# DeltaNet recurrence: a decayed product, two silus, two scalings and a gate take other places

### What does this kernel compute?

```python
conv = silu(sum(ext[:, i:i + t] * w_conv[i] for i in range(4)))
q, k, v = split(conv)                    # q, k normed per head
def step(S, (qi, ki, vi, gi, bi)):       # one chunk
    G = cumsum(gi); decay = exp(where(causal, G_i - G_j, -inf))
    A = eye + where(strict, (ki @ ki.T) * decay * bi, 0)
    vb = vi * bi; kb = ki * (bi * exp(G))
    sol = triangular_solve(A, [vb, kb])
    u = sol_v - sol_k @ S
    qk = (qi @ ki.T) * decay
    o = (qi * exp(G)) @ S + qk @ u
    kw = ki * exp(g_last - G)
    return S * exp(g_last) + kw.T @ u, o
o = rmsnorm(o, w_gnorm) * silu(z)
```

### What was edited?

VectorE: the decayed q k product leaves its place behind the lower triangle's product and stands behind the last merge; the silu of the k columns moves from behind the last merge to ahead of that merge's masked copy; the silu of the v columns moves from the end of the pass into the next pass, behind its first masked product. GpSimd: the two scalings that make vb and kbg are gone, the operands and the first level come ahead of z's gate. ScalarE: makes vb and kbg in eight activations with a scale per head, between two tanh of the convolution.

```diff
--- before.py
+++ after.py
@@ -798,11 +798,8 @@
             if t:
                 pool.wait_ge(qk_done, t)
             pool.tensor_tensor(dtu[:], dt[:], matrix(upper[:]), ALU.mult).then_inc(dtu_ready, 1)
-            pool.wait_ge(kb_ready, t + 1)
             if t >= 2:
                 pool.wait_ge(s_ps, t - 1)
-            pool.tensor_tensor(vb[:, par], qkv[:, par, 2, :].rearrange("p (h j) -> p h j", h=H), per_head(beta_v, t), ALU.mult).then_inc(vb_ready, 1)
-            pool.tensor_tensor(kbg[:, par], kb[:], columns(eg), ALU.mult).then_inc(kbg_ready, 1)
             pool.wait_ge(egl_ready, t + 1)
             pool.tensor_tensor(kw[:, par], qkv[:, par, 1, :].rearrange("p (h j) -> p h j", h=H), columns(egl), ALU.mult).then_inc(kw_ready, 1)
             pool.wait_ge(turned_ready, 3 * t + 2)
@@ -813,11 +810,11 @@
                 key_times_beta(t + 1)
             if there(t + 2):
                 pool.wait_ge(conv_ready, 3 * (t + 3))
-            if there(t):
-                gate_z(t)
             if there(t + 1):
                 operands(t + 1)
                 first_level(t + 1)
+            if there(t):
+                gate_z(t)
 
     def gdn_act(act):
         ch = Chain(act, asteps, 0)
@@ -922,6 +919,19 @@
             for i, (dst, b) in enumerate(((kT, KT_PS), (qT, QT_PS), (kbT, KBT_PS))):
                 act.wait_ge(turned_ps, 3 * t + i + 1)
                 act.activation(dst[:], bank(b), ACT.Copy).then_inc(turned_ready, 1)
+
+        def value_operands(t):
+            act.wait_ge(qkv_ready, 3 * (t + 1))
+            if t >= 2:
+                act.wait_ge(s_ps, t - 1)
+            for h in range(H):
+                last = act.activation(vb[:, t % 2, h, :], qkv[:, t % 2, 2, h * P:(h + 1) * P], ACT.Copy, scale=beta_v[:, t, h:h + 1])
+            last.then_inc(vb_ready, 1)
+            act.wait_ge(kb_ready, t + 1)
+            ch.sync()
+            for h in range(H):
+                last = act.activation(kbg[:, t % 2, h, :], kb[:, h, :], ACT.Copy, scale=eg[:, h:h + 1])
+            last.then_inc(kbg_ready, 1)
 
         def first_tap(t, g):
             if g == 0:
@@ -973,6 +983,9 @@
                 square_o(t - 1)
             if conv:
                 tanh_conv(t + 2, 1)
+            if prep:
+                value_operands(t + 1)
+            if conv:
                 square_qk(t + 2)
                 tanh_conv(t + 2, 2)
 
@@ -1066,6 +1079,8 @@
             dve.wait_ge(kk_ps, t + 1)
             dve.wait_ge(d_ready, t + 1)
             v.tensor_tensor(LT[:, t % 2], bank(KK_PS), dt[:], ALU.mult).then_inc(lt_ready, 1)
+
+        def decayed_qk(t):
             dve.wait_ge(dtu_ready, t + 1)
             v.tensor_tensor(qkT[:, t % 2], bank(QK_PS), dtu[:], ALU.mult).then_inc(qk_done, 1)
 
@@ -1127,6 +1142,8 @@
             norms = prep or there(t - 2)
             if n >= 1:
                 masked(t, 1)
+            if prep:
+                silu(t + 1, 2)
             if norms:
                 norm_begun(t + 1)
             if n >= 1:
@@ -1171,18 +1188,18 @@
                 merged(t, 5)
             if prep:
                 lower(t + 1)
+            if conv:
+                silu(t + 2, 1)
             if n >= 6:
                 masked(t, 6)
             if prep:
                 first_level(t + 1)
             if n >= 6:
                 merged(t, 6)
-            if conv:
-                silu(t + 2, 1)
+            if prep:
+                decayed_qk(t + 1)
             if out:
                 out_scaled(t - 1)
-            if conv:
-                silu(t + 2, 2)
             if t == -2:
                 constants()
             if t == TILES:
```

### What does the profiler show before the change?

The page is one execution under the profiler, slowest core; times in us unless marked ns, Lnnn a source line. Parts: engine busy times, 40 slices in busy tenths (PEclk is TensorE's granted clock), DMA queues, the critical chain, the costliest instruction groups (busy, mean ns, idle before and its releaser), DMA issues. The chain is left out here.

```text
span 2126.7 us, 23555 instructions
## 1 busy us (share of the span) xinstructions
PE 1631.9 (77%) x8809; PEld 818.7 (38%) x8809; DVE 1277.5 (60%) x2217; ACT 440.6 (21%) x1178; POOL 685.5 (32%) x571
## 2 busy tenths in 40 slices
PE   3699978897989955767675167888984499999980
PEld 2344334232323302656565134445542233333330
DVE  3999889888888854767764553566755111111117
ACT  2200000000000014545452012333330011111111
POOL 1146546554555632242431000000001243434413
PEclk9799965998989956888887567999996699999995
DMA  8688999999999994011100642010000899999857
GB/s 299 212 292 307 417 418 411 421 421 421 419 422 422 421 402 178 22 48 32 31 17 21 194 164 101 35 42 33 25 35 33 359 354 397 409 422 393 320 155 276
DMA packets 132104, 521.04 MB, mean 245 GB/s; under 512 B 27500, under 2 KB 49324, under 8 KB 88191
## 3 DMA queue, kind: packets, MB, share of 16 engines
q0 software_dynamic: 63792, 416.02, 48.6%
q1 hardware_dynamic: 67942, 103.46, 14.2%
q10 hardware_dynamic: 256, 0.07, 0.0%
HBM read 551.46 MB, written 52.89 MB: 284 GB/s over the span
## 5 line engine op out<-in xcount | busy, mean ns | idle before, releaser
L477 DVE TENSOR_TENSOR ram<-ram 128x2048 f32<-128x2048 f32 x128 | 293.1, 2290 | 74.9 <-DMA ram<-in_cache_k,pd_pages 71.5
L574 PE MATMUL ps<-ram 128*128 128x512 f32 (+1 forms) x768 | 311.3, 559 | 0.0
L484 DVE TENSOR_REDUCE ram<-ram 128x32 f32<-128x2048 f32 x128 | 291.5, 2278 | 0.0
L340 POOL DMA_INDIRECT ram<-in_cache_k,pd_pages x128 | 166.5, 1301 | 306.9 <-DVE ram L484 282.2
L347 POOL DMA_INDIRECT ram<-in_cache_v,pd_pages x128 | 209.8, 1639 | 102.9 <-PE ps L586 47.6
L586 PE MATMUL ps<-ram 128*32 128x512 f32 x1024 | 168.7, 751 | 95.6 <-DMA ram<-in_cache_v,pd_pages 88.4
L574 PEld LDWEIGHTS ps<-ram 128*128 128x128 f32 x768 | 149.0, 217 | 174.9 <-issue 174.9
L572 PE MATMUL ps<-ram 128*128 128x512 f32 x384 | 178.7, 620 | 0.0
L1725 POOL DMA_DIRECT2D scr_hn<-am_hn x9 | 6.1, 676 | 473.7 <-DVE am_hn L1856 473.7
L2329 PE MATMUL ps<-arena,ex_xT 128*64 128x512 f32 x704 | 155.9, 596 | 0.0
L399 ACT ACTIVATE ram<-ps 128x512 f32<-128x512 f32 (+1 forms) x75 | 41.0, 546 | 548.1 <-PE ps L574 332.7
(11 more groups left out here) (396 smaller groups left out, 2453.9 us busy)
## 6 DMA issues: line engine op xcount, KB each, us to landing
scr_ys<-ex_y SPq DMA_DIRECT2D x64, 256.0 KB, 7.2
ram<-in_w_in SPq DMA_DIRECT2D x7, 2048.0 KB, 20.7
scr_proj<-ram SPq DMA_DIRECT2D x39, 256.0 KB, 7.0
scr_projT<-ram SPq DMA_DIRECT2D x27, 256.0 KB, 8.3
ram<-scr_projT SPq DMA_DIRECT2D x8, 786.0 KB, 5.1
ram<-in_x SPq DMA_DIRECT2D x9, 512.0 KB, 4.3
x<-scr_proj SPq DMA_DIRECT2D x1, 4608.0 KB
am_x<-in_x SPq DMA_DIRECT2D x9, 512.0 KB, 3.6
```

Source lines behind the costliest of these rows:

```text
L340: pool.indirect_dma_start(out=keys[:, j % RING].rearrange("p a c -> p (a c)"), out_offset=None, in_=A["cache_k"].rearrange("g (l a) c -> ( ...
L477: v.tensor_tensor(keys[:, j % RING], keys[:, j % RING], bc(q[:, b:b + 1, :], P, CHUNK, HW), ALU.mult).then_inc(k_mult, 1)
L484: v.tensor_reduce(s[:, b % 2, CHUNK * i:CHUNK * (i + 1), :], keys[:, j % RING].rearrange("p a (c j) -> p a c j", j=DQ), AX_X, ALU.add).the ...
L574: last = pe.matmul(ps[:, 4 + u % 4, 0:wd], xT[:, t, c * P:(c + 1) * P], w_in[:, n % NW, c, 0:wd], start=(c == 0), stop=(c == KD - 1))
```

### How fast was the old version?

| | before |
|---|---|
| median of 3 runs | 2128.44 us |
| profiled execution | 2128.49 us |
| span of its profile | 2126.7 us |
| mean granted TensorE clock (share of full) | 0.853 |
| PE busy | 1631.9 us (77%) |
| VectorE (DVE) busy | 1277.5 us (60%) |
| ScalarE (ACT) busy | 440.6 us (21%) |
| GpSimd (POOL) busy | 685.5 us (32%) |

### What did the forecast say?

VectorE was taken to carry the recurrence's 35.25 us period, interlocked with PE's dependent merges. Savings of 6.2 us less 1 and 0.8 us gave 4.4 us in 7 to 8 tiles, 33 us: 2096 us, 8 in 10 between 2085 and 2110.

### Did it help?

Run time went down by 1.6%.

The changed kernel takes 2092.06 us (median of 4 runs, 2089.87 to 2095.59), 1.6% less, against 2128.91 us (4 runs) for the kernel before: a ratio of 0.9838, with a 95% interval of 0.9816 to 0.9859. The execution that was profiled took 2095.59 us, with a span of 2093.8 us, 32.9 us less than before.

A forecast was written before the change was run, and what follows sets the result against it.

The forecast's parts named there:

- VectorE's wait of 3.16 us vanishes: In the recurrence, GpSimd makes the masked matrix first and the decayed product stands behind the merge, so 3.16 us a tile vanish.
- The silu of v slides under the wait for the first merge: On VectorE, the silu moves under a 1.03 us wait, so its 0.69 us and 2.39 us tanh wait leave the path.
- 1 us is lost, since the first merge waits for the W product on PE: The first merge also waits for PE's 2.07 us W product, which can't start before the output is read; 1 us off.
- 0.8 us is lost to the late z: z's gate ends later, so the next z reaches in-order ScalarE later for its tanh; 0.8 us a tile taken off.
- the strongest way to no gain: Late z's load holds ScalarE, hence u's copy, normalisation and state, another 4.4 us a tile: 2128 us; same time 0.05.
- ScalarE's scalings cost nothing: ScalarE's eight more scalings fall into idle time that it has ahead of the squares, and should cost nothing.

### Why was the prediction right?

The forecast was 2096 us, with 2085 to 2110 us as its range; the kernel takes 2092.06 us, against 2128.91 us before. A pass, one tile's turn of the recurrence, went from 35.85 to 30.76 us. The main cause is that two waits of VectorE ahead of the tile's first merge are gone: 3.16 us a tile until the masked decay matrix was there, which GpSimd made only behind three instructions of z's gate, and 2.39 us for ScalarE's tanh ahead of the silu of v. The stretch in which both stood, from the lower triangle's product to the first merge's subtraction, fell from 14.00 to 9.06 us, 4.9 of the 5.1 us that a pass gained.

GpSimd's order has the largest share. With the gate alone put back in front, passes go from 30.76 to 34.18 us and the time to 2115.1 us; that is 3.4 of the 5.1 us. These 3.4 us are not the old wait come back: VectorE doesn't wait for GpSimd in that run. About 1.9 us come ahead of the first merge's subtraction, where PE waits for GpSimd's half of the first level, which its first merge starts from, and runs at its lower clock, and 1.8 us between it and the second merge's, where the granted clock was 0.70 against 1.00 in five of the changed kernel's six passes (0.3 us come back behind that). The silus are the second cause: with them alone put back, passes take 32.49 us, 1.7 us more, and the kernel 2103.5 us.

Point by point, as the forecast's sum had it (3.16 + 0.69 + 2.39 - 1 - 0.8, some 4.4 us a tile):

- VectorE's wait of 3.16 us vanishes. Right in size, and half right in its reason. The forecast credited both the masked matrix made first and the decayed product's later place. With the gate in front, the product's place makes no difference to the pass (34.13 us in front, 34.18 us behind the merge): VectorE's wait vanishes in the second case, but PE then waits 0.76 us for GpSimd's half of the first level, which the forecast left out, and its clock falls. Moving that half ahead by two instructions, with the gate still first, gives passes of 31.70 us and 2098.1 us.
- The silu of v slides under the wait for the first merge, so its 0.69 us and its wait of 2.39 us for the tanh leave the path. Over-sized: the wait is gone, but both silus still stand ahead of the first merge's subtraction, and VectorE has no wait left there to hide them under. Put back into the changed kernel, the silus cause waits of 2.5 us on VectorE and 3 us on PE in a pass, of which only 1.7 us lengthen it.
- 1 us is lost, since the first merge waits for the W product on PE. Not what the trace shows: in the pass of the new kernel that was read closely, PE ends the first merge 1.7 us before VectorE subtracts it, and the former wait of 1.03 us for it is gone. VectorE is late: z's gate now runs beside the norms, and two instructions of 0.17 us take 1.19 and 1.12 us. What was lost there is these 1.97 us.
- 0.8 us is lost to the late z. ScalarE does wait 2.3 to 4.4 us a tile for z's load, as forecast, but this costs nothing that was found: with two buffers for z the wait is gone, and passes take 30.83 us. This was also the strongest way to no gain, and it is ruled out.
- ScalarE's scalings cost nothing. True as far as the trace shows: no engine waits for them. The forecast gave them no gain either, and that was a term missing. With the scalings back on GpSimd and the product in front, passes take 32.66 us, 1.9 us more: GpSimd's work then lies beside more of VectorE's, and three small instructions are stretched instead of two, and the first level's 128x256 product takes 1.13 instead of 0.53 us.

The sum was 4.4 us in 7 to 8 passes, 33 us. The traces give 5.1 us in six passes, 3.2 us in the last and a loss of 0.5 us in the first, 33.3 us together. So the two waits were the right mechanism, and that the total agrees this closely is luck: terms that were wrong both ways made up for each other, and the larger gain of a pass made up for the smaller number of passes that had it. The parts undone one by one add up to more than the whole (3.4 + 1.7 + 1.9 = 7.0 us of 5.1), so they can't be added: with the gate back in front, putting the product back as well cost nothing more.

Two things stay open: what the decayed product's later place is worth by itself, and how much of the 3.4 us of the gate would be left at an equal clock (0.81 of full in that stage with the gate first, 0.96 in the changed kernel).

### What carries over to other kernels?

On an engine that works in program order, put what the next step of another engine's chain waits for ahead of what is wanted only a pass later; look for all such products and not only for the one that the wait names, since taking the named wait away uncovers the next one behind the same obstacle (34.13 us a pass with the first wait, 34.18 us with the second). Undo each move alone in the finished kernel, and add up neither the waits nor the parts: here a silu and its wait, 3.1 us together, were worth 1.7 us, and three parts came to 7.0 of 5.1 us. Compare the two traces over the stretch in which the wait stood: it showed 4.9 of the 5.1 us. And when work moves in time on GpSimd, look at which VectorE instructions it then runs beside.

### What did the runs show of the hardware?

In these traces a GpSimd instruction can hold up a VectorE instruction until it ends. In the pass of the changed kernel that was read closely, the stretched norm instruction of VectorE that starts at 1002.74 ends at 1003.93, and the GpSimd instruction that began 0.11 us ahead of it ends at 1003.90; the one that starts at 1004.17 ends at 1005.29, and GpSimd's at 1005.26. An instruction between them, which starts in a gap of GpSimd's, takes 0.17 us. So a VectorE instruction on 12 columns can cost nearly a whole GpSimd instruction on 512 columns. The Trainium skill's page "SBUF — State Buffer", section "Who interferes with whom", says that VectorE instructions with two inputs in SBUF, or in a mode that uses both ports, contend with GpSimd, and that the one that comes first keeps the ports that they share for its whole instruction. The trace agrees on the second of the two instructions, which has two inputs (1.12 us for 0.17 us); the first has one input, and no run shows in which mode it ran (1.19 us).

TensorE's granted clock changed from pass to pass with the same instructions in the same order: 1.00 in four of the six passes of the changed kernel that were compared and 0.89 in two. In those two the W product on PE took 2.04 and 2.05 us, at the lower of the clock's two levels (1.2 and 2.4 GHz), against 1.13 us in the pass that was read closely; in that pass and in the second of the two, PE had waited 1.18 us for VectorE just before it. Yet these passes were only 0.2 and 0.9 us longer than the 30.75 us at full clock. What the lower level cost depends on whether the chain went through PE there. Up to the first merge's subtraction, 9.24 and 9.22 us stand against 9.01 us, since VectorE comes to that merge later than PE ends it, or waits 0.22 us. Between that subtraction and the next merge's, one of the two passes was still at the lower level at first, and PE was busy for 6.00 of 6.05 us. The upper row is a pass at full clock, the lower one that pass (columns: stretch and its length in us, busy us and instructions of PE, PEld, DVE, ACT and POOL, granted clock, DMA share, GB/s):

```profile
974.97:979.79 4.82, 4.27 (x66) 3.42 (x64) 4.40 (x17) 2.33 (x7) 0.00 (x0) 1.00 0.82 221
943.53:949.58 6.05, 6.00 (x68) 4.17 (x68) 4.44 (x18) 2.89 (x9) 0.00 (x0) 0.82 0.67 190
```

There the lower level cost 1.2 us.
